# Hybrid decoder step on 8 cores: earlier and later first fetches and sample steps, each place's attention steps in two parts, and a third output piece begun ahead of the norm

## The diff under test

- Fetches: each of the first seven steps now asks for one query chunk and one pair of input blocks in turn, the first key weights follow ahead of the last query chunk, and the last input blocks come after it. The squares and splits of the inputs follow at their chunks. Several raw weights are fetched or split one or two items later.
- First steps: the sample key scores start at place 5 and not 3, their first transposes at 4 and not at the start of the keys; the transpose and refill of the key ring start with them. Several other late steps move by one place.
- Splits: each half of a key or query item and each value slot is issued in two parts ("half" and "rest", "vslot" and "vrest"). Of a place's list of steps the first half stands behind the item, and the second half (`held`) between the two parts of the next one.
- The last pair's values go to the bank `turned` and not to a slice of `o`, so they don't wait for the copy of the pair before.
- `turned` and `o` become the two banks of `third`, and the output projection's third piece is begun at place 96, bank by bank as these come free; the dense stage does only the other half of its sums.

```diff
--- before.py
+++ after.py
@@ -75,9 +75,9 @@
     DIL: [("k", 0, 2), ("k", 1, 1), ("k", 2, 0), ("v", 1, 2), ("v", 0, 1), ("k", 3, 0), ("v", 3, 2), ("v", 2, 1)]}
 CHUNKS = {SB: [("k", 0), ("k", 1), ("v", 0), ("k", 2), ("k", 3), ("v", 1)],
           DIL: [("k", 0), ("k", 1), ("k", 2), ("v", 0), ("k", 3), ("v", 1)]}
-MOVES_AT = {("k", SB, 0): (1,), ("k", SB, 1): (1,), ("v", SB, 0): (1, 3, 6), ("k", SB, 2): (0, 2), ("k", SB, 3): (0, 2),
+MOVES_AT = {("k", SB, 1): (1,), ("v", SB, 0): (1, 2, 4, 6), ("k", SB, 2): (0, 2), ("k", SB, 3): (0, 2),
             ("v", SB, 1): (1, 3), ("k", DIL, 2): (1,), ("v", DIL, 0): (1, 3, 5), ("k", DIL, 3): (1,)}
-NEW_VALUES_AT = {(SB, 0): 8, (SB, 1): 10, (SB, 3): 28, (SB, 2): 33, (DIL, 1): 59, (DIL, 0): 64, (DIL, 3): 80, (DIL, 2): 82}
+NEW_VALUES_AT = {(SB, 0): 9, (SB, 1): 11, (SB, 3): 29, (SB, 2): 33, (DIL, 1): 59, (DIL, 0): 64, (DIL, 3): 80, (DIL, 2): 81}
 
 
 class Plan:
@@ -117,12 +117,10 @@
                     put(value, "value", pp)
         for (k, j), m in NEW_VALUES_AT.items():
             put(m, "vnew", k, j)
-        for n in range(16 + DU):
-            put(3 + 2 * n, *(("sk", n) if n < 16 else ("dk", n - 16)))
-
-            if n + 2 < 16 + DU:
-                put(4 + 2 * n, "kturn", n + 2)
-        put(2, "kturn", 1)
+        scores_at = [5 + 2 * n for n in range(16)] + [37, 39, 40, 42, 43]
+        for n, m in enumerate(scores_at):
+            put(m, *(("sk", n) if n < 16 else ("dk", n - 16)))
+            put(m - 1 if n < 2 else scores_at[n - 2] + 1, "kturn", n)
         for turn in range(2):
             put(5 + 2 * turn, "pick", turn)
         put(45, "snew")
@@ -131,52 +129,63 @@
             put((50, 57, 66, 73)[n], "sv", n)
             for x in range(QUARTERS):
                 put(51 + 8 * n + 2 * x, "so", n, x)
-        put(82, "so_new", SB)
-        put(82, "so_add", SB)
-        put(83, "own", SB)
-        put(84, "natural", SB)
-        put(84, "dnew")
-        put(85, "dmax")
-        put(87, "dsum")
-        put(89, "dv", 0)
-        put(90, "dv", 1)
-        for n, m in ((0, (91, 91)), (1, (92, 93)), (2, (95, 95))):
+        put(83, "so_new", SB)
+        put(83, "so_add", SB)
+        put(84, "own", SB)
+        put(85, "natural", SB)
+        put(85, "dnew")
+        put(86, "dmax")
+        put(88, "dsum")
+        put(90, "dv", 0)
+        put(91, "dv", 1)
+        for n, m in ((0, (92, 92)), (1, (93, 94)), (2, (95, 95))):
             for x in range(2):
                 put(m[x], "do", n, x)
         put(90, "squares", SB)
         put(91, "norm", SB)
-        put(92, "dv", 2)
-        put(93, "so_new", DIL)
+        put(93, "dv", 2)
+        put(94, "so_new", DIL)
         put(95, "so_add", DIL)
         put(95, "own", DIL)
 
         for step in (("ahead",), ("out", 0, 0), ("out", 0, 1), ("natural", DIL), ("value", 2 * PAIRS - 2), ("value", 2 * PAIRS - 1),
-                     ("squares", DIL), ("out", 1, 0), ("norm", DIL), ("out", 1, 1)):
+                     ("squares", DIL), ("out", 1, 0), ("norm", DIL), ("out", 1, 1), ("out", 2, 1),
+                     ("out", 2, 0)):
             put(96, *step)
         for m in after:
 
             after[m].sort(key=lambda s: s[0] == "exp")
         self.steps = []
         m = -2 * 2 * PAIRS
+        held = []
         for c, (what, k, j) in enumerate(self.chunks):
             self.steps.append(("chunk", c))
             if what != "v":
                 for b in range(1 if what == "q" else 3):
                     for half in range(2):
                         self.steps.append(("half", c, b, half))
+                        self.steps += held
+                        self.steps.append(("rest", c, b, half))
                         if half:
                             self.steps.append(("item", c, b))
                         if m >= 0:
-                            self.steps += after[m]
+                            middle = (len(after[m]) + 1) // 2
+                            self.steps += after[m][:middle]
+                            held = after[m][middle:]
                         m += 1
                 continue
             for s in range(VSLOTS):
                 self.steps.append(("vslot", c, s))
+                self.steps += held
+                self.steps.append(("vrest", c, s))
                 for tile in range(TILES):
                     if (3 * KC * (tile + 1) - 1) // (2 * KC) == s:
                         self.steps.append(("item", c, tile))
-                self.steps += after[m]
+                middle = (len(after[m]) + 1) // 2
+                self.steps += after[m][:middle]
+                held = after[m][middle:]
                 m += 1
+        self.steps += held
         for m in range(m, 120):
             self.steps += after[m]
 
@@ -242,9 +251,7 @@
 
     NX, NS = 6, 4
     GROUPS = KC // 2
-    group_at = {("chunk", g): [g] for g in range(GROUPS)}
-    for g in range(GROUPS, 2 * GROUPS):
-        group_at["chunk", g + 1] = [g]
+    group_at = {("chunk", g): [g] for g in range(2 * GROUPS)}
     group_at["half", KEYS_AT, 0, 1] = list(range(2 * GROUPS, 3 * GROUPS))
 
     def group_cols(g):
@@ -301,10 +308,10 @@
 
     raw_loads_at, splits_at, lows_at = {}, {}, {}
     k0, k1, v0, k2, k3, v1 = (plan.chunk_of[what, SB, j] for what, j in CHUNKS[SB])
-    raw_loads_at.update({k0: [1, 2], k1: [3], v0: [4], k2: [5, 6], k3: [7], v1: [8]})
-    splits_at.update({(k0, 1): [1], (k0, 2): [2], (k1, 0): [3], (v0, 2): [4], (k2, 0): [5], (k2, 1): [6], (k3, 0): [7], (v1, 2): [8]})
-    lows_at.update({("item", k0, 1): [1], ("vnew", SB, 0): [2], ("vnew", SB, 1): [3], ("item", v0, 2): [4], ("item", k2, 0): [5],
-                    ("vnew", SB, 3): [6], ("vnew", SB, 2): [7], ("item", v1, 2): [8]})
+    raw_loads_at.update({k0: [1], k1: [2, 3], v0: [4], k2: [5, 6], k3: [7], v1: [8]})
+    splits_at.update({(k0, 1): [1], (k1, 1): [2], (k1, 2): [3], (v0, 4): [4], (k2, 1): [5], (k2, 2): [6], (k3, 1): [7], (v1, 4): [8]})
+    lows_at.update({("item", k0, 1): [1], ("vnew", SB, 0): [2], ("vnew", SB, 1): [3], ("item", v0, 4): [4], ("item", k2, 1): [5],
+                    ("vnew", SB, 3): [6], ("vnew", SB, 2): [7], ("item", v1, 4): [8]})
     k0, k1, k2, v0, k3, v1 = (plan.chunk_of[what, DIL, j] for what, j in CHUNKS[DIL])
     raw_loads_at.update({k0: [9, 10], k1: [11], k2: [12], v0: [13], k3: [14, 15]})
     splits_at.update({(k0, 1): [9], (k0, 2): [10], (k1, 1): [11], (k2, 1): [12], (v0, 2): [13], (k3, 0): [14], (k3, 1): [15]})
@@ -358,7 +365,7 @@
     load_at = {}
     for r in range(3, len(dmas)):
         q = r - 3
-        place = ("item", KEYS_AT, 1) if q == 0 else ("kturn", q) if q < NK + NKD else value_step[q - NK - NKD]
+        place = ("kturn", q) if q < NK + NKD else value_step[q - NK - NKD]
         load_at.setdefault(place, []).append(r)
 
 
@@ -366,6 +373,8 @@
         return pp // PAIRS, pp % PAIRS
 
     def value_sums(pp):
+        if pp == 2 * PAIRS - 1:
+            return ps["turned"][:, 0:OWN]
         return ps["o"][:, pp % PAIRS * OWN:(pp % PAIRS + 1) * OWN]
 
     def new_rows(k):
@@ -473,18 +482,12 @@
                 slot = loads_of[n][3]
                 sp.dma_start(w_raw[:, slot, 0, :], a["w_in"][KEYS_AT + n]).then_inc(w_loaded[slot], 16)
 
-            for c in range(NQ):
+            for c in range(KEYS_AT):
+                if c == KEYS_AT - 1:
+                    load_weights(0)
                 load_query(c)
                 load_x(c)
-            for g in range(NQ, NX):
-                load_x(g)
-            for c in range(NQ, KEYS_AT - 1):
-                load_query(c)
-                if c < KEYS_AT - 2:
-                    load_x(NX + c - NQ)
-            load_weights(0)
-            load_query(KEYS_AT - 1)
-            for g in range(NX + KEYS_AT - 2 - NQ, 3 * GROUPS):
+            for g in range(KEYS_AT, 3 * GROUPS):
                 load_x(g)
             load_table()
             for s in steps:
@@ -629,10 +632,10 @@
         def _(pe):
             acc, s_ps, t_ps, a_ps = (ps[n] for n in ("acc", "scores", "turned", "sample"))
 
-            def half_item(c, b, half):
+            def half_item(c, b, half, rest):
                 what, k, j = chunks[c]
                 i = plan.first_item[c] + b
-                if half == 0:
+                if half == 0 and not rest:
                     if what == "q":
                         pe.wait_ge(query_loaded[c % NQ], 16 * (c // NQ) + 16)
                     elif c == KEYS_AT and b == 0:
 ...
@@ -663,23 +668,26 @@
                     if first_keys:
 
                         order = [(kc, 2) for kc in range(KC)] if half else [(kc, part) for kc in range(KC) for part in range(2)]
-                    for kc, part in order:
+                    middle = len(order) // 2
+                    for kc, part in order[middle:] if rest else order[:middle]:
                         w, x = ((w_hi, x_hi), (w_hi, x_lo), (w_lo, x_hi))[part]
```

(45 more changed lines are left out.)

## What the kernel has to compute

```python
def _finish(x, o_a, o_b, g_sb, g_dil, w_out, g_mlp, w_up, w_down):
    mixed = concat([rmsnorm(flat(o_a), g_sb), rmsnorm(flat(o_b), g_dil)]) @ w_out
    x = x + mixed
    hdn = relu(rmsnorm(x, g_mlp) @ w_up)
    return x + square(hdn) @ w_down

# for the prompt (1024 tokens) and for the samples (8 sequences of 8 tokens)
qa, ka, va, qb, kb, vb = split(rmsnorm(x, g_attn) @ w_in)     # w_in 1024 x 3072, 8 + 8 heads of 64
# heads A, stick-breaking, strictly causal; a sample also sees 4096 paged keys
z = qa @ ka.T / 8 + sb_bias
log_1m = where(mask, log_sigmoid(-z), 0)
o_a = where(mask, exp(log_sigmoid(z) + cumsum(log_1m, reverse=True) - log_1m), 0) @ va
# heads B, window attention with dilations (128,1), (512,4), (2048,16), relative bias,
# the three outputs weighted by their softmax denominators; a sample also sees a 2048-key window
o_b = combine(softmax(qb @ kb.T / 8 + bias) @ vb)
y = rmsnorm(_finish(x, o_a, o_b, ...), g_final)              # w_out 1024x1024, w_up 1024x4096, w_down 4096x1024
# returned: y_prompt, y_sample, the new keys and values of both, the moved windows
```

## Baseline

| | |
|---|---|
| time, median of three runs | 493.28 us (490.11 to 511.96) |
| the profiled execution, its own time | 490.7 us |
| its span, slowest core (core 7) | 489.1 us |
| spans of the eight cores | 478.6 to 489.1 us |
| mean granted TensorE clock of core 7 | 0.977 |
| TensorE matmuls busy | 453.0 us, 93% of the span |
| VectorE, ScalarE, GpSimd busy | 189.2, 139.3, 104.2 us |
| DMA | 93.73 MB, mean 192 GB/s |

### Profiler output for the unedited kernel

The page is one execution under the profiler, slowest core; times in us unless marked ns, Lnnn a source line. Parts: engine busy times, 40 slices in busy tenths (PEclk is TensorE's granted clock), DMA queues, the critical chain, the costliest instruction groups (busy, mean ns, idle before and its releaser), DMA issues. The chain is left out here.

```text
span 489.1 us, 11887 instructions; the slowest of 8 cores (478.6 to 489.1 us)
## 1 busy us (share of the span) xinstructions
PE 453.0 (93%) x4570; PEld 415.4 (85%) x4570; DVE 189.2 (39%) x362; ACT 139.3 (28%) x298; POOL 104.2 (21%) x80
## 2 busy tenths in 40 slices
PE   2797799899899999999999998899799999999995
PEld 2696678888798889979889787798799999999994
DVE  3864877958454626235150421720203222100002
ACT  4736215453313444304234132352220000000001
POOL 1437324221312130534626033000000000000000
PEclk9979799999899999999999999999899999999999
DMA  7979462653856441457487474134999999993001
GB/s 208 317 240 236 110 213 73 182 176 95 255 182 183 164 130 33 152 179 221 136 199 253 122 256 140 45 76 150 334 336 332 334 338 344 364 379 129 1 1 46
DMA packets 26549, 93.73 MB, mean 192 GB/s; under 512 B 6336, under 2 KB 10176, under 8 KB 21584
## 3 DMA queue, kind: packets, MB, share of 16 engines
q1 hardware_dynamic: 21008, 74.91, 47.5%
q0 software_dynamic: 4800, 17.53, 12.3%
q10 hardware_dynamic: 688, 0.53, 0.5%
HBM read 91.39 MB, written 10.16 MB: 208 GB/s over the span
## 5 line engine op out<-in xcount | busy, mean ns | idle before, releaser
L668 PE MATMUL both_acc<-pr_x_parts,pr_w_parts 128*128 128x344 f32 x576 | 105.2, 336 | 2.6 <-DVE pr_x_parts L1263 2.6
L690 PE MATMUL both_acc<-pr_w_parts,pr_x_parts 128*128 128x256 f32 x768 | 101.0, 286 | 0.5 <-ACT at_V L1042 0.5
L668 PEld LDWEIGHTS both_acc<-pr_x_parts,pr_w_parts 128*128 128x128 f32 x576 | 93.9, 195 | 8.5 <-issue 6.7
L690 PEld LDWEIGHTS both_acc<-pr_w_parts,pr_x_parts 128*128 128x128 f32 x768 | 93.4, 188 | 5.8 <-issue 4.7
L556 POOL TENSOR_TENSOR pr_w_parts<-ra_w_raw,pr_w_parts 128x1024 fp32r<-128x1024 f32 x15 | 36.3, 2419 | 49.1 <-PE at_misc L704 44.9
L1666 ACT ACTIVATE de_square<-de_x 128x136 f32<-128x136 f32 x8 | 2.1, 308 | 108.9 <-DVE de_x L1678 108.9
L1027 ACT ACTIVATE at_wT<-at_turned 128x512 f32<-128x512 f32 x32 | 19.1, 598 | 43.7 <-PE at_turned L736 43.7
L1640 PE MATMUL de_third<-de_h,de_w 128*128 128x136 f32 x256 | 30.0, 279 | 0.0
L1640 PEld LDWEIGHTS de_third<-de_h,de_w 128*128 128x128 f32 x256 | 29.8, 190 | 0.0
L1333 DVE STREAM_TRANSPOSE at_kT<-at_ring 128x1024 f32<-128x1024 f32 x21 | 25.9, 1234 | 7.1 <-DMA at_ring<-in_cache_sb_k,pr_k_rows 6.8
L570 POOL DMA_INDIRECT at_ring<-in_cache_sb_k,pr_k_rows x16 | 17.1, 1068 | 49.0 <-DVE at_kT L1333 47.1
(11 more groups left out here) (189 smaller groups left out, 612.9 us busy)
## 6 DMA issues: line engine op xcount, KB each, us to landing
de_w<-in_w_rest SPq DMA_DIRECT2D x36, 1024.0 KB, 15.9
ra_w_raw<-in_w_in SPq DMA_DIRECT2D x16, 512.0 KB, 5.4
qu_w_query<-in_w_in SPq DMA_DIRECT2D x8, 512.0 KB, 10.3
at_stay<-by_distance SPq DMA_DIRECT2D x8, 512.0 KB
out<-in_win_k SPq DMA_DIRECT2D x8, 510.0 KB
out<-in_win_v SPq DMA_DIRECT2D x8, 510.0 KB
fi_x<-in_x_bank SPq DMA_DIRECT2D x8, 344.0 KB, 11.0
at_ring<-in_win_k SPq DMA_DIRECT2D x4, 512.0 KB, 4.1
```

Source lines behind the costliest of these rows:

```text
L668: last = pe.matmul(acc[:, i % 2, 0:BANK], w[:, kc, :], x[:, kc, cols], start=(kc == 0 and part == 0), stop=(kc == KC - 1 and part == 2))
L690: last = pe.matmul(acc[:, i % 2, 0:2 * P], x[:, kc, tile * P:(tile + 1) * P], w[:, :, kc, :], start=(kc == 0 and part == 0), stop=(kc == K ...
```

## Timing with the edit

Change in run time: +1.7%.

The changed kernel takes 498.9 us (median of four runs, 497.14 to 499.59) against 492.47 us of the kernel before on the same chip; the ratio is 1.0169, with a 95% interval of 1.0124 to 1.0214. By the ratio the change makes the kernel slower by about 8 us. The 492.47 us count in one run of 511.96 us, in which the chip was in a slower state, and the ratio leaves it out.

What follows compares the result with a forecast made beforehand. The prediction took TensorE as the bound, its matmuls busy 453.0 of 489.1 us. Gains of 2 + 4 + 2 + 1 = 9 us, some turning into other waits, left about 7: 486.3 us, range 479 to 493.5.

Steps and rivals of the forecast that it cites:

- The term for the divided lists: Across the interleaved step lists: a few small waits go, kinds of matmul alternate more often; taken to cancel at 1 us gained.
- The strongest way to the other side: Divided lists: some sixty more projection/attention changes at 0.1 us or more, later sample keys, some waits back; about 496 us.
- the fetches: Query chunks: two input groups less ahead of the fifth shorten TensorE's wait and half clock at 24 to 30 us; 2 us.
- the sample steps: First sample steps, near 46 to 55 us: two places later with split lists, most waits and low clock return; 4 us.
- The handoff: At the second norm: a third piece's first half fills TensorE's 2.5 us wait; with the last pair's copy wait, 2 us.

## Looking back

### Why the prediction was wrong

The prediction was 486.3 us (479 to 493.5), a gain of 7 us; the kernel took 498.9 us against 492.47, ratio 1.0169. The main cause is the division of each place's list of attention steps, half of which now stands between the two parts of the next projection item: with the lists whole again and all else of the change kept, the kernel took 489.21 us against 489.98 (ratio 1.0002), and the kernel before with the divided lists alone took 496.02 us (ratio 1.0136).

**The term for the divided lists had the wrong sign.** The prediction let removed waits and more changes of product kind cancel, at 1 us gained. The divided lists cost about 8 us, and most of it, about 5.5 us, is one transfer. In the first value chunk of heads B, the step that uses cached values stood right behind a score; divided, it is held back behind another eight products, and the score isn't. The score releases two loads of position bias (1 MB), the used slot a gather of the next values (0.5 MB). So their order turns round. Core 2, kernel before, then the changed one, GpSimd's and SyncE's issues from the timeline:

```profile
243.01 0.94 POOL L570 DMA_INDIRECT at_ring<-in_cache_sb_v,pr_v_rows  x1 [5.13 <-PE at_sample L836]
```

```profile
243.20 0.80 SPq L407 DMA_DIRECT2D at_stay<-by_distance  x2
244.19 1.85 SPq L450 DMA_DIRECT2D out<-in_win_v  x2
```

```profile
257.78 0.94 POOL L573 DMA_INDIRECT at_ring<-in_cache_sb_v,pr_v_rows  x1 [5.30 <-PE at_sample L844]
```

```profile
256.82 0.80 SPq L416 DMA_DIRECT2D at_stay<-by_distance  x2
257.82 2.32 SPq L459 DMA_DIRECT2D out<-in_win_v  x2
```

Before, the gather goes 0.2 us ahead of the bias loads; now it goes 1 us behind them, and with two window copies (510 KB each) on its heels. In the 12 us from 256 us on, the gathers moved 0.07 MB and the other queue 1.57 MB. TensorE comes to the values at 270.4 us and gets them at 274.67:

```profile
269.80 0.60 PE L744 MATMUL both_third<-keep_consts,at_take 128*128 128x128 f32 x4
274.67 0.63 PE L844 MATMUL at_sample<-at_ring,at_wT_s 128*16 128x128 f32 x16 [4.27 <-DMA at_ring<-in_cache_sb_v,pr_v_rows]
275.23 1.82 PE L698 MATMUL both_acc<-pr_w_parts,pr_x_parts 128*128 128x256 f32 x8
```

The eight products behind the wait take 1.82 us, and the same eight take 1.2 us elsewhere: the granted clock had fallen to its lower level, and its mean from 275.2 to 278.6 us is 0.55. With the three window copies moved to a later chunk the wait and this half clock are gone on all cores, and the kernel takes 491.3 us (ratio 1.0056). That shows that the copies are needed for the damage. That the turned order is needed as well rests on the traces, and no kernel turned the order alone. With whole lists the gather goes first again (247.46 us, bias loads at 247.65), the same copies run, and TensorE waits at most 0.2 us for it. From issue to landing, on the cores whose trace has the landing, the gather took 8.2 to 13.1 us ahead of the bias loads with the copies running (kernel before and whole lists), 12.8 to 17.7 us behind them (changed kernel; 11.6 to 15.8 us in the kernel before with the divided lists alone), and 6.7 to 9.1 us behind them without the copies. TensorE came to the values 13.5 us after the gather's issue in the kernel before and 12.6 us after it in the changed one (core 2).

The turned order doesn't settle it on each core. All eight cores of the changed kernel issue the gather 0.95 us behind the bias loads, but the wait is 3.4 to 5.4 us on five of them, 1.8 and 0.4 us on two, and none on core 3. By the packets in the trace, the 4 KB packets of the bias loads took 358 to 554 ns on average on the five and 249 to 285 ns on the other three; without the copies it was 236 to 390 ns. On core 2 these loads ran from 258.0 to 267.7 us, no packet of a gather went between 258.2 and 267 us, and the copies' packets began only at 267.1. So the gather stood first behind the bias loads and then beside the copies. Why the bias loads' packets took so long on some cores stays open, and so does how copies that haven't begun on a core could make them longer there.

The Trainium skill's page "DMA: Bandwidth & Descriptors", section "Issuing engines are not separate DMA queues", says that transfers from all issuing engines end up on the same 16 DMA engines; this trace agrees, as far as it goes: in the 12 us in which GpSimd's gather gets almost nothing, SyncE's queue takes 86.3% of the 16 engines' time. The same page's "Queues, rings and completion order" has a DMA engine take turns, packet by packet, between the queues for which it has work; here 31 packets of the gathers stand beside 304 of the other queue, so that either the turns were not even or the gather's packets were not ready, and the trace doesn't tell which.

The rest of the loss, some 2.7 us, wasn't taken apart. The means of the cores with the copies later and with whole lists differ most in the second value chunk of heads A: 38.6 us with 3.4 us of half clock, where TensorE waits for VectorE's window logits 2.3 us in one piece, against 36.9 us with none, where it waits 0.6 and 1.7 us. In the kernel before, the division costs as much mostly by another wait: TensorE's longest wait for a copy by ScalarE grew from 3.1 to 8.2 us (core 5).

**The strongest way to the other side came near in its time, and its main mechanism did not hold.** It said that some sixty more changes between projection and attention products, at 0.1 us or more, together with waits that come back, end near 496 us. Waits did come back. The traces count 31 more returns to the projection (111 against 80), sixty-two changes if the way out is counted as well, and they are as good as free. Between two products of a value slot, four transposes cost 0.44 us in the kernel before, a sample score 0.785 us, and both in a row 1.22 us, as much as the two apart (starts of the products around them, less three usual distances). Eighty small products put into the projection added 10.6 us, their returns included, but a second one beside each, with no further return, added 15 us: it is the work that costs. A time near the forecast of a rival is no proof of its mechanism.

**The first steps gave nothing back (forecast: 2 us from the fetches, 4 us from the sample steps).** From the first query product to the end of the second key chunk the mean of the cores went from 64.6 to 65.8 us. The half clock of the query chunks fell from 3.4 to 0.4 us, as forecast, but their stretch stayed at 21.9 us against 21.7: the wait for query weights, 3.5 us in one piece before, is 4.4 us in three (slowest cores). The wait for the sample keys near 46 us (2.4 us) went too. But VectorE, which the prediction took as full in the first 50 us and which idled 6.8 us there for the first gather of keys (core 7 of the kernel before), now has 16 small copies of the queries in that place, and its input splits, which start right behind them, take far longer than before. Core 2 of the changed kernel, VectorE's timeline, then its splits (shortest, median and longest in ns), then GpSimd's timeline:

```profile
38.10 5.18 DVE L1458 COPY pr_qd<-at_qs 32x32 f32<-32x32 f32 x16
43.31 5.86 DVE L1275 SCALAR_TENSOR_TENSOR pr_x_parts<-fi_x,keep_consts,pr_x_parts 128x208 fp32r<-128x208 f32 x6
```

```profile
L1275 DVE SCALAR_TENSOR_TENSOR pr_x_parts<-fi_x,keep_consts,pr_x_parts x8: 419/617/2506, 43.3 to 49.9; 128x208 fp32r<-128x208 f32 x8
```

```profile
46.12 2.47 POOL L559 TENSOR_TENSOR pr_w_parts<-ra_w_raw,pr_w_parts 128x1024 fp32r<-128x1024 f32 x1
```

Six splits take 5.86 us where six took 2.12 us before (core 7), and one of them takes 2.5 us, just as long as GpSimd's subtraction of the low weights, which now falls into the same stretch and ran at 57 us before. This is so on all eight cores: one split of 2.50 or 2.51 us, begun while that subtraction ran. The Trainium skill's page "SBUF — State Buffer", section "SBUF: two separate sides", says that VectorE and GpSimd share a pair of ports under an exclusive lock, and that a VectorE operation with two inputs in SBUF blocks for the whole of a GpSimd operation that reads there and started first; the two durations agree with it. The low weights and the sums of the input squares on GpSimd stand beside the splits; no run separated them. The wait for the split inputs grew from 2.6 to 4.6 us (slowest cores; mean of the cores 2.6 to 3.9), and the half clock of the first key chunk from 4.7 to 9.0 us, mean of the cores. The step that failed took it that later sample steps free VectorE, when the change filled the gap with other work; so the 6 us forecast for fetches and sample steps became a loss of about 1 us.

**What the moved steps gained later was given back.** The third key chunk of heads A is 3.4 us shorter, and the value chunks before and behind it are 2.6 and 3.7 us longer. Part of the latter is the wait for the logits of the window keys, 0.6 us before and now 2.3 us on all cores, as their scores stand closer together; with whole lists it is still 2.3 us (0.6 and 1.7), so the growth is of the moved places. With these scores evenly spaced it went, and one of 6.6 us came, behind two scans on VectorE: 502.77 us (ratio 1.0269).

**The handoff, the output projection's third piece begun ahead of the second norm, held (forecast 2 us).** The wait for the second norm fell from 2.5 to 0.6 us, and the two stretches from the last projection product to the end went from 147.9 to 145.6 us (mean of the cores). It did turn into a small new wait on some cores, 1.2 and 0.6 us on core 2, for output weights in transit.

With the lists whole, the gain of the handoff and the losses of the other parts cancel: ratio 1.0002.

### What to carry to other kernels

When a list of steps is divided or a step is held back, compare not only what each engine waits for, but in which order the transfers of different engines are now issued: a gather of 0.5 MB that had been asked for 0.2 us ahead of 1 MB of bias loads and 1 MB of copies, and then 1 us behind the former, cost TensorE up to 5.4 us on a core, with 3 us at half clock behind it (mean of the cores). Count a wait of several us on TensorE with the half clock behind it, and look at all cores, since the slowest sets the time and the same order cost one core 5.4 us and another nothing. Compare DMA traffic of two kernels in stretches that begin at the same step, not at the same time. Before a gap on a helper engine is booked as a gain, look at what the change puts into it.

### What the hardware showed beyond what was expected

- A change of kind between TensorE products had no price of its own that shows: four transposes and a sample score cost 0.44 and 0.785 us apart and 1.22 us in a row, although the second product after each return starts about 0.1 us late (203 to 232 ns behind the first where 118 is usual); the distance ahead of it is shorter instead: the first starts as little as 28 ns behind the start of the last transpose.
- A product of one column isn't small: 0.19 us for each second one of a pair (the trace has two records for each product, of 209 to 230 ns, which overlap).
- A queue with a transfer asked for can go 9 us without a packet while another is served: on core 2 of the changed kernel, with a gather issued at 257.78 us, none of GpSimd's gathers between 258.2 and 267 us against 251 packets (0.96 MB) of SyncE's queue, with the DMA engines busy for 85.5% of it at 109 GB/s. The data packets of both are of 4 KB.
- The same bias loads took 215 to 554 ns for a 4 KB packet, as means of 256 packets on different cores, with the same copies asked for behind them; the runs don't show why.
- A VectorE operation of 0.42 us took 2.50 or 2.51 us on each of eight cores when GpSimd ran an operation of 2.47 us beside it.
